# Cache attention: one of the four key sums of a sequence made by ScalarE

### What is the reference?

```python
def diff_attn_sample(q, k_new, v_new, k_past, v_past, lam):
    T = q.shape[1]
    P = k_past.shape[1]
    scale = HEAD_DIM ** -0.5
    s_past = jnp.einsum('bqhcd,bshcd->bhcqs', q, k_past, preferred_element_type=jnp.float32) * scale
    s_new = jnp.einsum('bqhcd,bshcd->bhcqs', q, k_new, preferred_element_type=jnp.float32) * scale
    s_new = jnp.where(jnp.tril(jnp.ones((T, T), dtype=bool)), s_new, -jnp.inf)
    w = diff_combine(jnp.concatenate([s_past, s_new], axis=-1), lam).astype(v_new.dtype)
    return (jnp.einsum('bhqs,bshe->bqhe', w[..., :P], v_past)
            + jnp.einsum('bhqs,bshe->bqhe', w[..., P:], v_new))
```

### What does the change do?

ACT makes the sums of the first quarter of sequences 2 to 7. DVE still multiplies that quarter, signals `product_ready`, and goes on. ACT runs 32 activations of 64 columns, each with an accumulated output that is one element per partition of `sS`; they are spread over the pass as 4, 8, 4 and 16, the last 16 between the exponentials and the diagonals. DVE waits for the last of them before it takes the sequence's maximum, and SP waits for it before it loads over half 0 of those keys.

```diff
+            summed_too = {}
+
             def half(kind, seq, k):
 
                 s, _ = cache_slot(kind, seq, k)
+                if s in summed_too:
+                    sp.wait_ge(product_summed, summed_too.pop(s))
+                if kind == "k" and k == 0 and seq >= 2:
+                    summed_too[s] = seq - 1
                 pages(keys if kind == "k" else vals, seq, k, s, *free[s])
                 free[s] = used(kind, seq, k)
...
+            for s in summed_too:
+                sp.wait_ge(product_summed, summed_too[s])
             for n, s in enumerate((0, 1)):
                 load(s, columns("b_w_o", n, 0))
...
+            def sum_products(s, first, count):
+
+                slot, _ = cache_slot("k", s, 0)
+                if first == 0:
+                    act.wait_ge(product_ready, s - 1)
+                for x in range(first, first + count):
+                    part = wring[:, slot, HD * x:HD * (x + 1)]
+                    i = act.activation(part, part, ACT.Copy, accum_out=sS[:, s, x // 16, x % 16:x % 16 + 1])
+                if first + count == 32:
+                    i.then_inc(product_summed, 1)
+
             for s in range(2, NB + 2):
+                shared = s < NB
                 if s + 1 < NB:
                     spread(s + 1)
+                if shared:
+                    sum_products(s, 0, 4)
                 head(s - 2)
+                if shared:
+                    sum_products(s, 4, 8)
...
                 if s <= NB:
                     key_exp(s - 1)
+                    if shared:
+                        sum_products(s, 12, 4)
                     exps(s - 1)
+                    if shared:
+                        sum_products(s, 16, 16)
                     diagonals(s - 1)
...
                 keys = wring[:, slot, q * 2 * D:(q + 1) * 2 * D]
-                link(dve.tensor_tensor(keys.rearrange("p (g n) -> p g n", g=2), keys.rearrange("p (g n) -> p g n", g=2),
-                                       qbc[:, s % 2:s % 2 + 1, :].to_broadcast([P, 2, D]), ALU.mult))
+                pages_ = keys.rearrange("p (g n) -> p g n", g=2)
+                i = dve.tensor_tensor(pages_, pages_, qbc[:, s % 2:s % 2 + 1, :].to_broadcast([P, 2, D]), ALU.mult)
+                if s >= 2 and k == 0 and q == 0:
+                    i.then_inc(product_ready, 1)
+                    return
+                link(i)
...
             def largest(s):
 
                 dve.wait_ge(keys_used, 2 * (s + 1))
+                if s >= 2:
+                    dve.wait_ge(product_summed, s - 1)
```

More of the change, by code:

```diff
@@ L365, in build @@
         keys_used = sem("keys_used")
+        product_ready = sem("product_ready")
+        product_summed = sem("product_summed")
         values_used = sem("values_used")
```

### Where does the old version spend its time?

One profiled execution on the slowest core, in us unless ns is written; L12 is line 12 of the kernel. 1 busy time (PEld: TensorE's weight loads), 2 busy tenths in 40 slices (PEclk: granted clock), 3 DMA queues, 4 the chain that ended last, 5 costly groups with the idle time before them and its releaser, 6 DMA issues.

```text
span 1179.6 us, 14918 instructions
## 1 busy us (share of the span) xinstructions
PE 1001.9 (85%) x5754; PEld 589.6 (50%) x5754; DVE 500.4 (42%) x910; ACT 289.8 (25%) x495; POOL 36.3 (3%) x53
## 2 busy tenths in 40 slices
PE   2899798999999998799967656588879999999994
PEld 1597584733333344589843334247656333333443
DVE  0433637311111112747759997935374111111125
ACT  1243225311111111453221122134153111111111
POOL 2000003000000000000000000000040000000000
PEclk9699799899999998799977777777888999999997
DMA  9965836199999999752779987984621999999940
GB/s 317 387 249 180 320 144 227 59 414 427 428 429 428 429 428 390 268 214 84 269 277 430 407 332 273 343 298 147 244 109 69 430 428 428 428 428 429 427 207 37
DMA packets 62224, 361.67 MB, mean 307 GB/s; under 512 B 4754, under 2 KB 4947, under 8 KB 45396
## 3 DMA queue, kind: packets, MB, share of 16 engines
q1 hardware_dynamic: 60900, 357.27, 75.8%
q0 software_dynamic: 1264, 3.59, 0.9%
HBM read 357.57 MB, written 3.28 MB: 306 GB/s over the span
## 4 chain that ended last, share of the span: by engine, by line
PE 59%; DVE 18%; DMA 12%; SPq 4%; ACT 3%; issue 3%; DVEq 0%; ACTq 0%
PE gu L658 17%; PE pj L414 15%; PE gu L670 7%; DMA wring<-in_moe_w_up 7%; PE pj L688 4%; DVE reg L2087 4%; DVE wring L2084 4%; DMA wring<-in_ada_w 4%; PE gu L483 4%; PE tb L448 3%; PE pj L516 3%; PE tb L692 2%; SPq L1149 2%; SPq L1147 1%; PE tb L445 1%
## 5 line engine op out<-in xcount | busy, mean ns | idle before, releaser
L658 PE MATMUL gu<-wring,ws 128*64 128x512 f32 x1056 | 235.2, 598 | 3.2 <-DMA wring<-in_moe_w_up 3.2
L1950 DVE TENSOR_TENSOR tokB<-tokB,tb 128x256 f32<-128x256 f32 x33 | 13.9, 421 | 343.1 <-ACT tokB L1398 343.1
L658 PEld LDWEIGHTS gu<-wring,ws 128*64 128x64 f32 x1056 | 76.2, 137 | 158.5 <-issue 153.3
L670 PE MATMUL gu<-wring,tokB 128*64 128x512 f32 x528 | 119.2, 592 | 0.0
L1387 ACT ACTIVATE tokB<-gu 128x512 f32<-128x512 f32 x33 | 35.5, 1075 | 312.1 <-PE gu L658 312.1
L670 PEld LDWEIGHTS gu<-wring,tokB 128*64 128x64 f32 x528 | 39.3, 137 | 74.3 <-issue 74.3
L2084 DVE TENSOR_TENSOR wring<-wring,tokB 128x2048 f32<-128x2048 f32 x32 | 73.1, 2284 | 5.2 <-ACT tokB L1264 3.1
L516 PE MATMUL pj<-wring,cT 128*32 128x512 f32 x384 | 58.9, 741 | 19.1 <-DMA wring<-in_ada_w 19.1
L1264 ACT ACTIVATE reg<-pj 128x264 f32<-128x264 f32 (+1 forms) x85 | 35.8, 422 | 158.7 <-PE pj L414 90.2
L414 PE MATMUL pj<-yT_rounded,wlo 128*128 128x264 f32 x256 | 74.3, 290 | 0.0
L2087 DVE TENSOR_REDUCE reg<-wring 128x32 f32<-128x2048 f32 x32 | 73.1, 2286 | 1.1
(11 more groups left out here) (368 smaller groups left out, 1622.5 us busy)
## 6 DMA issues: line engine op xcount, KB each, us to landing
wring<-in_moe_w_gate SPq DMA_DIRECT2D x33, 2048.0 KB, 13.5
wring<-in_moe_w_up SPq DMA_DIRECT2D x33, 2048.0 KB, 17.9
wring<-in_moe_w_down SPq DMA_DIRECT2D x33, 2048.0 KB, 20.0
wring<-in_ada_w SPq DMA_DIRECT2D x24, 2048.0 KB, 13.1
wring<-in_cache_k SPq DMA_DIRECT2D x64, 512.0 KB, 5.6
wring<-in_cache_v SPq DMA_DIRECT2D x64, 512.0 KB, 6.0
wring<-in_a_w_in SPq DMA_DIRECT2D x4, 2048.0 KB, 19.9
wring<-in_a_w_out SPq DMA_DIRECT2D x2, 2048.0 KB, 16.5
```

What stands on the lines that cost most here:

```text
L658: m = pe.matmul(gu[0][SPAN * i:SPAN * (i + 1), :], xe64[:, s // 3, k, :], both[i][:, k, :], start=(k == 0), stop=(k == C - 1))
L670: m = pe.matmul(gu[1][SPAN * h:SPAN * (h + 1), :], aT64[:, k, :], w[:, k, 512 * h:512 * (h + 1)], start=(k == 0), stop=(k == FB - 1))
```

### What were the times without the change?

| what | value |
|---|---|
| median time | 1177.98 us (1177.28 to 1179.3) |
| the profiled execution: time, span | 1181.51 us, 1179.6 us |
| busy over the span: PE, DVE, ACT | 1001.9, 500.4, 289.8 us |
| DVE, products of quarters (L2084) | 32, 73.1 us in all, 2284 ns each |
| DVE, sums of quarters (L2087) | 32, 73.1 us in all, 2286 ns each |
| 682 to 709 us: busy PE, DVE, ACT | 15.62, 26.48, 5.29 of 27 us |
| 655 to 682 us: busy PE, DVE, ACT | 16.99, 26.48, 6.75 of 27 us |
| 627 to 655 us: DMA share, GB/s | 1.01, 428 |
| 682 to 709 us: DMA share, GB/s | 0.92, 351 |
| 709 to 736 us: busy DVE, ACT; DMA share, GB/s | 20.65, 5.16 of 27 us; 0.70, 266 |

### Faster or slower?

Run time went down by 0.96%.

| | before | after |
|---|---|---|
| median time, five executions each | 1177.98 us (1175.71 to 1179.3) | 1167.32 us (1163.07 to 1168.97) |
| ratio of the means, 95% interval | 1 | 0.9904 (0.988 to 0.9927) |
| span of the profiled execution | 1179.6 us | 1165.6 us |
| DVE busy | 500.4 us | 486.8 us |
| ACT busy | 289.8 us | 335.8 us |

The kernel is 10.7 us faster. In the tables, sequences are numbered from 0, so sequence 2 is the third and its pass is the first of the six that the change touches. A pass is counted from the first key product of one sequence to that of the next. Behind sequence 7, the last, no key product follows, so its pass is counted to the first rotary step behind it.

What follows compares the result with a forecast made beforehand. The prediction took DVE alone to bound the passes from the second to the eighth sequence. Five passes at 2.2 us less give 11 us, the first changed pass nothing: 1167 us, range 1162 to 1173.5 us.

Steps and rivals of the forecast that it cites:

- A pass is bounded by DVE, and a sum taken off it is 2.3 us: Second to eighth sequence: DVE alone holds each 24.4 us pass; one sum takes 2.29 us, so a pass could be 22.1.
- The first of the six passes gains nothing: First changed pass: DVE already waits 1.75 us for the fourth sequence's keys behind a full DMA queue; an earlier DVE waits longer.
- ACT just about keeps up, at 0.34 us for an activation with its read, and a pass takes 22.2 us: ACT in each changed pass: 32 activations take 11 us; the last sixteen end at 21.8 us, DVE asks at 21.5.
- The place of the activations: Within a changed pass: sixteen lie early in gaps, the last sixteen between exponentials, ending some 16.4 us in, and diagonals.
- The values, loaded later over the key slots, and the weights behind the loop cost nothing: Loads: 8.4 MB a pass at 428 GB/s takes 19.6 us, inside 22.2; next projection's weights come no later than now.
- The prediction's way to a slower end: ACT's last sixteen: 0.37 us plus read 0.19 unoverlapped take 9 us; pass about 25.8 us, end near 1185; slower chance 0.08.

### Why was the prediction right?

The main cause: in five of the six changed passes nothing but DVE's own work, and steps that start from it, sets the length, and each lost one sum of 2.29 us from DVE's work. Three of these passes fell from 24.4 to 22.1 us, the one with a wait for PE from 30.6 to 28.2, and one by 1.8 us only: 11.07 us together. The first pass gained nothing, and the whole kernel became 10.7 us faster, 1167.32 us. With the sum left out altogether, by DVE and by ACT, two ordinary passes took 22.27 and 22.26 us, 0.17 us of it for zeros written in their place, and the time was 0.9911 of before against 0.9904: behind the first pass, making the sums on ACT costs no time. The first pass took 26.23 us without them and 26.83 with them.

That 1167 us was met to 0.3 us is partly luck. Single executions of the kernel spread from 1163.07 to 1168.97 us, the 0.6 us given back in the first pass were not in the sum, and neither was the tenth of a microsecond more that each ordinary pass gained.

**A pass is bounded by DVE, and a sum taken off it is 2.3 us.** Right in what it makes of the sum: behind the first pass the gains were 2.33, 2.31, 2.32, 1.80 and 2.31 us. That nothing but DVE holds the chain, as the prediction put it, leaves out the pass of sequence 5, where DVE waits 5.9 us for PE before and after the change. The wait starts from DVE's own last step and so moved with it, which is why it cost the forecast nothing. The 1.80 is the pass in which PE, behind a block of transposes, had the rotary step's input ready 0.34 us late for the faster DVE; slightly longer steps behind it make up the rest.

**The first of the six passes gains nothing.** Right, and the step that a count of removed sums (six times 2.29, 13.7 us) would miss. The keys of the fourth sequence come over a DMA queue that is full, at 428 GB/s; DVE's wait for them grew from 1.75 to 4.77 us. With only this sequence's sum moved to ACT the kernel took 0.9994 of the time before (0.997 to 1.0018), and its wait was 4.61 us; with only the other five moved it took 0.989, all of the gain.

**ACT just about keeps up, at 0.34 us for an activation with its read, and a pass takes 22.2 us.** This term was mis-sized: an activation took 0.24 us from start to start. The sixteen last ones ended 20.1 us into the pass, not at 21.8, and DVE asked for them at 21.7 (the prediction had 21.5), so ACT had 1.6 us to spare where the forecast had it just late. It moved the time by only 0.1 us a pass, because by either size DVE hardly waits.

The rows that the 0.34 us came from are dearer than the new instructions (before; line, engine, operation, tiles, count, then busy us and mean ns of one):

```profile
L1487 ACT ACTIVATE ws<-kst,pst 128x128 f32<-128x128 f32 x24 | 7.7, 390 | 28.3 <-DVE pst L2138 28.3
L1476 ACT ACTIVATE yT<-gu,pst 128x256 f32<-128x256 f32 x14 | 6.6, 468 | 0.0
...
L1476 ACT ACTIVATE yT<-gu,pst 128x128 f32<-128x128 f32 x14 | 5.1, 363 | 28.4 <-DVE pst L2132 28.4
...
L1279 ACT ACTIVATE reg<-reg 128x144 f32<-128x144 f32 x6 | 1.9, 324 | 26.0 <-DVE reg L2110 26.0
```

The new activations have 64 columns and took 247 ns. They are plain copies from SBUF to SBUF. The nearest row is L1487, the same function from SBUF to SBUF, with 128 columns and a per-partition factor as an operand: 390 ns, 143 more. The columns are some 53 ns of that (128 more of them cost 105 ns in L1476, 468 against 363), and the other 90 ns, an estimate, go with the operand; L1279, with 144 columns but without such an operand, took 324 ns. The prediction took 0.01 us off for both. The Trainium skill, ScalarE: Activation LUTs, section What ACT_TABLE_LOAD costs, gives 186 ns + 0.833 ns for each column with immediates and about 93 ns more for each such operand; for 64 columns that is 239 ns, near the 247 ns of the trace. The same section has back-to-back activations overlap by about 93 ns, and the trace agrees: four of 390 ns took 1.28 us in a row. In the new sums a read stands between two activations. It starts 0.15 us after its activation, and the next activation starts 0.09 us after the read, so the read adds 0.09 us to the step.

**The place of the activations.** The prediction put the last sixteen between the exponentials and the diagonals and counted ACT's slack there. That was right in kind: what counts is the stretch between the exponentials and the maximum, not ACT's busy share. With all 32 activations in that stretch, DVE waited 2.1 to 2.2 us for them in each of the four ordinary passes behind the first, these took 24.4 to 24.9 us instead of 22.1 to 22.6, and the time was 0.9986 of before (0.9966 to 1.0005), though DVE had six sums fewer and ACT was busy for only 11.2 of the 25 us between 625 and 650 us.

**The values, loaded later over the key slots, and the weights behind the loop cost nothing.** Right: after the first pass no wait for keys stands in the trace, and the first weights of the next projection were issued at 753.1 us instead of 760.6.

**The prediction's way to a slower end**, activation and read one after the other at 0.56 us, did not come: they overlap, 0.24 us for both.

### What carries over to other kernels?

Count what a removed instruction is worth pass by pass: where a transfer already ends last, it is worth nothing, and the wait only grows. When work moves to an engine that has idle time, find the latest stretch between its own deadlines, add up what lands there, and put the rest into earlier gaps; the engine's busy share says nothing about that. Price a short activation from rows with the same kinds of operands, and take off the columns that it lacks: the 0.34 us, taken from rows with twice the columns and a per-partition operand, was 0.10 us too much for each.

### What did the runs show of the hardware beyond that?

In the three kernels whose ACT makes sums in the first of the changed passes, that pass took 26.83, 26.68 and 26.81 us; in the three where it doesn't, 26.22, 26.23 and 26.00. Its end is the arrival of the fourth sequence's keys over a DMA queue that runs at 428 GB/s. Counted from the first issue of the value loads ahead of those keys, DVE's product of them began after 33.09, 32.86 and 32.95 us with such sums, and after 32.52, 32.48 and 32.51 us without. So with ACT's sums in the pass the keys seem to come 0.35 to 0.6 us later; that is one profiled execution of each kernel. The three without sums have DVE early in one case and late in two, so an earlier DVE is not the reason. What in the sums delays the keys no run tells, and it stays open.
